# Decoder layer on eight cores: one up projection and B's LayerNorm quadrants moved in the schedule, and B's x issued behind the first weights

**Profiler page.** The page is one execution under the profiler, slowest core; times in us unless marked ns, Lnnn a source line. Parts: engine busy times, 40 slices in busy tenths (PEclk is TensorE's granted clock), DMA queues, the critical chain, the costliest instruction groups (busy, mean ns, idle before and its releaser), DMA issues.

```text
span 2325.2 us, 32989 instructions; the slowest of 8 cores (2316.1 to 2325.2 us)
## 1 busy us (share of the span) xinstructions
PE 2234.0 (96%) x11706; PEld 1055.7 (45%) x11706; DVE 908.6 (39%) x1402; ACT 641.3 (28%) x1093; POOL 382.0 (16%) x429
## 2 busy tenths in 40 slices
PE   4999999999999999899999999999999999989997
PEld 1444455444444445444444445544444444544443
DVE  4222535422542144623362225642245224554215
ACT  4101245203330135421241013440224012442012
POOL 1420045000000006400000001800000000450000
PEclk9999999999999999999999999999999999999999
DMA  9779468896532131231252122232125211222211
GB/s 165 156 143 194 81 133 165 179 178 135 161 135 94 57 109 47 85 128 65 87 172 86 66 85 93 80 98 98 53 85 174 98 53 64 101 80 78 100 50 73
DMA packets 132302, 248.85 MB, mean 107 GB/s; under 512 B 38064, under 2 KB 93872, under 8 KB 117296
## 3 DMA queue, kind: packets, MB, share of 16 engines
q0 software_dynamic: 67504, 159.92, 28.3%
q1 hardware_dynamic: 64640, 86.83, 11.8%
HBM read 222.04 MB, written 60.85 MB: 122 GB/s over the span
## 4 chain that ended last, share of the span: by engine, by line
PE 83%; DVE 5%; ACT 4%; issue 3%; DMA 3%; SPq 2%; DVEq 0%; ACTq 0%; POOL 0%; POOLq 0%
PE bank L606 44%; PE bank L619 25%; PE bank L630 4%; PE bank L694 2%; PE bank L668 2%; PE bank L593 2%; SPq L1213 2%; PE bank L639 1%; DVE h_sb L881 1%; PE bank L689 1%; ACT ub L796 1%; DMA wr<-ffn_w_up 1%; DVE sqsum L866 1%; DVE x_sb L981 1%; DMA wr<-ffn_w_gate 1%
## 5 line engine op out<-in xcount | busy, mean ns | idle before, releaser
L606 PE MATMUL bank<-h_sb,wr 128*128 128x512 bf16 x5376 | 1172.0, 380 | 12.9 <-DMA wr<-ffn_w_gate 9.8
L606 PEld LDWEIGHTS bank<-h_sb,wr 128*128 128x128 bf16 x5376 | 526.5, 98 | 649.5 <-issue 21.0
L619 PE MATMUL bank<-actT_sb,wr 128*128 128x512 bf16 x2816 | 611.8, 379 | 0.0
L908 DVE TENSOR_TENSOR actT_sb<-bank,tmpf 128x512 bf16<-128x512 f32 x352 | 241.7, 691 | 821.9 <-PE bank L606 743.4
L737 ACT ACTIVATE tmpf<-bank 128x512 f32<-128x512 f32 (+1 forms) x374 | 213.2, 573 | 1125.5 <-PE bank L606 1102.8
L619 PEld LDWEIGHTS bank<-actT_sb,wr 128*128 128x128 bf16 x2816 | 275.4, 98 | 330.0
L920 DVE SCALAR_TENSOR_TENSOR x_sb<-bank,x_sb 128x512 f32<-128x512 f32 (+1 forms) x272 | 179.3, 662 | 335.7 <-PE bank L619 335.4
L714 ACT ACTIVATE sqf<-x_sb 128x512 f32<-128x512 f32 (+1 forms) x272 | 162.1, 605 | 318.0 <-DVE x_sb L920 215.8
L881 DVE SCALAR_TENSOR_TENSOR h_sb<-x_sb,vecs_sb,stt 128x512 bf16<-128x512 f32 x192 | 142.7, 814 | 31.8 <-ACT stt L729 31.8
L1023 POOL TENSOR_TENSOR actT_sb<-actT_sb 128x262 f32<-128x262 f32 (+4 forms) x136 | 120.8, 888 | 59.9 <-ACT actT_sb L751 28.6
L1013 POOL DMA_DIRECT2D wr<-keep_d x48 | 26.2, 545 | 569.6 <-PE bank L606 567.4
(11 more groups left out here) (87 smaller groups left out, 903.5 us busy)
## 6 DMA issues: line engine op xcount, KB each, us to landing
wr<-keep_g POOLq DMA_DIRECT2D x24, 1024.0 KB, 6.6
wr<-keep_u POOLq DMA_DIRECT2D x24, 1024.0 KB, 8.1
wr<-keep_d POOLq DMA_DIRECT2D x24, 1024.0 KB, 5.8
x_sb<-xT SPq DMA_DIRECT2D x64, 256.0 KB, 10.3
outT<-x_sb SPq DMA_DIRECT2D x64, 256.0 KB, 4.7
wr<-keep_g POOLq DMA_DIRECT2D x12, 768.0 KB, 6.3
wr<-keep_u POOLq DMA_DIRECT2D x12, 768.0 KB, 8.1
wr<-keep_d POOLq DMA_DIRECT2D x24, 384.0 KB, 5.1
```

What stands on the lines that cost most here:

```text
L606: ins = t.matmul(ps[:, 0:n], lhsT=w[:, k, fi * 128:(fi + 1) * 128], rhs=h_of(s)[:, k, :], start=(k == 0), stop=(k == KC - 1))
L619: ins = t.matmul(ps[:, 0:n], lhsT=w[:, fl % 8, dl * 128:(dl + 1) * 128], rhs=act_of(s)[:, fl, :], start=(fl == 0), stop=(fl == FCH - 1))
L908: v.tensor_tensor(out=act_of(s)[:, fl, :], in0=bank[b][:, 0:n], in1=tmpf[k % NTMP][:, 0:n], op=ALU.mult).then_inc(bank_free[b], 1)
```

**Starting point.**

| | before |
|---|---|
| two timed runs | 2366.97 and 2747.09 us (median 2557.03) |
| profiled execution, time | 2326.76 us |
| its span, slowest core | 2325.2 us (cores: 2316.1 to 2325.2) |
| mean granted TensorE clock, each core | 0.991 to 0.993 |
| TensorE busy | 2234.0 us, 96% |
| VectorE, ScalarE, GpSimd busy | 39%, 28%, 16% |
| chain that ended last | TensorE 83%, VectorE 5%, ScalarE 4%, issue 3%, DMA 3%, SyncE's queue 2% |
| mean of a Silu that evicts a gate (L737) | 573 ns, 374 of them |

**Task.**

```
x = x + 0.5 * swiglu(rmsnorm(x, ffn1_norm), ffn1_w_gate, ffn1_w_up, ffn1_w_down)
h = rmsnorm(x, mix_norm)
a, g, p = split(h @ w_in)                      # 512 + 512 + 512 columns
u = causal_depthwise_conv(a * sigmoid(g), conv_dw, conv_dw_b)      # width 31
u = silu(layernorm(u, conv_ln_g, conv_ln_b))
conv_out = u @ conv_pw
pool_out = multiscale_pool(p, pool_w, pool_scale)   # trailing means over 2, 4, 8, 16, minus the token
x = x + concat(conv_out, pool_out) @ w_out
x = x + 0.5 * swiglu(rmsnorm(x, ffn2_norm), ffn2_w_gate, ffn2_w_up, ffn2_w_down)
return rmsnorm(x, final_norm)
# swiglu(h) = (silu(h @ w_gate) * (h @ w_up)) @ w_down
# x: (4, 8192, 1024) float32; d_ff = 2816
```

**Change tried.** Two things change in the lists that the engines follow. In the second FFN of every tile the hooks of B move one up step ahead: each LayerNorm quadrant behind A's up steps 0, 1 and 2 in place of 1, 2 and 3, B's output projections behind step 4 in place of 5, and B's norm and `h` behind step 5 in place of 6. So five of A's first eight up steps stand ahead of the projections, and three behind, two of them behind B's norm. And in the first tile SyncE waits for the first piece of the gate and of the up weights before it issues the mask, the positions and B's x.

```diff
--- before.py
+++ after.py
@@ -216,11 +216,11 @@
         wo_b.append(("sq", j, 2, B, KC - 1, KC))
         if j + 1 < nt:
             wo_b.append(("load", j + 1, A))
-        hooks = {("up", A, 1): [("lnq", j, B, 0), ("yr", j, B, 0)],
-                 ("up", A, 2): [("lnq", j, B, 1), ("yr", j, B, 1)],
-                 ("up", A, 3): [("lnq", j, B, 2), ("yr", j, B, 2), ("lnq", j, B, 3), ("yr", j, B, 3)],
-                 ("up", A, 5): wo_b,
-                 ("up", A, 6): [("norm", j, 2, B), ("h", j, 2, B)],
+        hooks = {("up", A, 0): [("lnq", j, B, 0), ("yr", j, B, 0)],
+                 ("up", A, 1): [("lnq", j, B, 1), ("yr", j, B, 1)],
+                 ("up", A, 2): [("lnq", j, B, 2), ("yr", j, B, 2), ("lnq", j, B, 3), ("yr", j, B, 3)],
+                 ("up", A, 4): wo_b,
+                 ("up", A, 5): [("norm", j, 2, B), ("h", j, 2, B)],
                  ("down", B, 0): [("norm", j, 3, A)], ("down", B, 1): [("out", j, A)]}
         if j + 1 < nt:
 
@@ -1166,6 +1166,9 @@
                     e.dma_start(out=plf, in_=plT_d).then_inc(c_pl, 16)
                     continue
                 if j == 0 and s == B:
+
+                    for i in range(2):
+                        need.wait_ge(w_first[i][0], 16)
                     e.dma_start(out=mask, in_=mask_d).then_inc(c_mask, 16)
                     e.dma_start(out=posb[:], in_=pos_d).then_inc(c_pos, 16)
                 if j > 0 and s == A:
```

**Estimate beforehand.** It took TensorE, busy for 96% of the span, to bound the kernel: 2326.8 us plus about 12 for four tiles less 2 at the start gives 2337 us, 8 times in 10 between 2319 and 2375.

**Effect.** Run time went up by 0.65%.

| | before | after |
|---|---|---|
| time, median | 2330.26 us (all 10 runs, from 2326.63) | 2342.82 us (11 runs, 2340.69 to 2345.91) |
| ratio | | 1.0065, 95% interval 1.0053 to 1.0076 |
| profiled execution, span of the slowest core | 2325.2 us | 2343.1 us |
| mean span of the eight cores | 2321.9 us | 2337.9 us |
| mean granted TensorE clock, each core | 0.991 to 0.993 | 0.986 to 0.988 |

The change makes the kernel 0.65% slower, about 15 us. The two times of before that stand ahead of the prediction, 2366.97 and 2747.09 us, are both of disturbed executions; the others of that kernel lie at 2327 to 2332 us or, disturbed as well, above 2500, and the ratio is that of the undisturbed ones alone.

What follows compares the result with a forecast made beforehand.

Steps and rivals of the forecast that it cites:

- mechanism for the tiles: Before B's output projections in each of four tiles: one up projection less ahead lengthens TensorE's wait for y, 2.9 us a tile.
- the start: First tile: first weights land some 7 us sooner, B's x about 3 us later; 2 us off in all.
- the longer low clock: After the wait for y in a tile: TensorE's low clock may last a little longer, say 0.4 us.
- the wait's own size: TensorE's wait for y: arrives 3.5 us sooner, quadrants start 0.6 us earlier, so it grows by 2.9 us.
- The 0.39 us: Before B's first gate: the only idle time the moved up projection can fill behind the statistics, 0.39 us.
- The strongest way to a slower end: Late banks delay y's evictions, 6 us a tile, and late weights cost 25 us in the first tile: 2376 us.
- Banks that come free late: In each tile, banks opened by the reserved projections come free late and delay y's evictions, 6 us a tile.
- the late weights: First tile, in the slower case: first weights that arrive late cost another 25 us.

**Why the prediction named the right place and made it too small.**

The kernel became 15 us slower (ratio 1.0065, interval 1.0053 to 1.0076). The prediction had said 10 us, from 2326.8 to 2337 us, and 2342.8 was measured. Its range of 2319 to 2375 us holds the time, and no change by over 2% came, as it said. Its mechanism for the tiles was right; two terms of its sum were not: the start, taken as 2 us less, showed no gain by itself (0.7 us more on cores 0 to 3), and the longer low clock, taken as 0.4 us a tile, measured 0.9. That is 2.7 and 2 us, about the 5 us that the sum lacks.

**The main cause, shown.** In each tile TensorE waits for `y`, the LayerNorm output of half-tile B, before B's output projections, and the change takes one of six up steps away from in front of that wait. `y` comes 0.56 us sooner, TensorE 3.45 us sooner, so the wait grew from 3.35 to 6.2 us. With the schedule half of the change alone the kernel took 1.0077 of the time before (1.0056 to 1.0098; 13.8 us on cores 0 to 3), and with the start half alone 0.9993 (0.9983 to 1.0003). When B's projections read another tile and waited for nothing, six and five up steps ahead took 0.9914 and 0.9929 of the time before, with intervals that overlap: within that noise the order costs only through the wait.

**Right: the wait's own size.** The prediction took 3.5 us for the up step less 0.6 us for one eviction that the quadrants no longer stand behind, 2.9 us. Traces of both kernels give 6.21 - 3.33 = 2.88 us in the last tile. The 0.39 us that TensorE had waited before B's first gate is gone, as it had counted.

**Too small: the low clock behind the wait.** It allowed 0.4 us a tile. The 16 matmuls behind the wait took 5.02 us before and 5.94 after, 0.9 us more. In the rows of one such place the clock stayed at 0.50 (1.2 GHz) for 2.7 us of matmuls before, and for 5.3 after. The Trainium skill, TensorE: Matmul & The Clock Gate, Part 1, says that the half-rate clock is the default and that activity releases it. The traces agree: after 6.2 us without a matmul the clock was at 0.50 when work came back in the place shown, and in none of the 31 places read did the 16 matmuls run at full pace. With it the sum of a tile is 2.9 + 0.9 - 0.4 = 3.4 us, 14 us for four; the distances between waits grew by 3.1 to 3.7 us.

**Failed: the start.** The change also holds the loads of B's x behind the first weights, and the prediction took 2 us off for it, on the ground that these weights would come some 7 us sooner and B's x about 3 us later. The first up step did start 7.6 us sooner on the slowest core, but took 8.64 us in place of 5.52, since its first matmuls followed the pieces of `h`, 0.66 us apart. B's x came 9 us later (all of it at 34.1 us in place of 24.8). That did not delay B's norm, which came at 35.4 us in place of 38.9 (means of eight cores); it delayed the other pieces of the first weights, which GpSimd issues only behind B's x. The prediction had the second up step wait for them; the steps behind it waited too, and the halo's up steps, which follow, began at 68.5 us in place of 65.5, or at 66.4 with this half of the change alone. On the chip the start alone gave 0.9993, that is 4 us less to 0.7 us more, and 0.7 us more by the mean span of cores 0 to 3, so a gain of 2 us isn't excluded, but none is seen. In the two traces of the whole change the first tile up to its wait for B's `y` is 2.5 us longer: 3.0 us at the halo's up steps less the 0.56 us by which `y` comes sooner. This stretch moved by -3.9 to +12.7 us between the two traces on single cores; how much of the 2.5 us is the change stays open.

**The reason of the start, in part open.** With the other weight pieces issued at once, ahead of the wait for B's x, the wait for weights vanished, B's norm came at 41.4 us in place of 35.9, and the kernel took 1.0022 of the time before (1.0009 to 1.0035). In that order, and in the kernel before, the DMA engines were busy throughout the first 40 us (a share of 1.03 and 1.11 on core 4), so there the loads look like the limit. With the change the share was 0.74, and 0.14 from 19 to 22 us: the wait of SyncE gives the first weights the engines for themselves and then leaves them nearly idle until B's x is issued. No run removes both the crowding and this gap, so that the loads bound the start is argued and not shown. The Trainium skill, DMA: Bandwidth & Descriptors, Queues, rings and completion order, says that a DMA engine takes packets in turn from the queues that have work. The traces agree as far as they show it: a first gate piece without B's x beside it was there by 18.6 us, and one beside B's x at 26.2 us.

**The strongest way to a slower end did not come.** Banks that come free late did not delay `y`, which came 0.56 us sooner, and the late weights cost no 25 us in the first tile.

**What the two schedule parts do apart.** The quadrants one step sooner with six up steps still ahead took 0.9979 of the time before (0.9967 to 0.9991), 5 us less. The prediction had priced that part at 0.6 us a tile; it was 0.8, some 3 us for four. The rest is again the clock: with a wait of 2.3 us the 16 matmuls behind it ran at 2.4 GHz throughout in 15 of 32 places, against 5 of 32 in the kernel before, and took 0.5 us less as a mean.

**What to carry to other kernels.**

Work that stands ahead of a wait covers it only if what is waited for does not depend on that work: moving one unit of it behind the wait adds the whole unit to the wait, and it pays only where it fills idle time of the same size behind (here 0.39 us for 3.45). Price a wait of the matmul engine with the low clock that follows, from rows of a shorter and a longer wait. At a start, an early first matmul is no gain in itself; look at when the last of the loads has landed, and whether a wait that puts one load ahead of another leaves the DMA engines idle.

**What the runs showed of the hardware that I had not expected.**

- The cost of the low clock rises with the wait. Behind waits of 2.3 us the 16 matmuls took 4.50 us as a mean, behind 3.35 us 5.02 (4.91 with the start half of the change alone), behind 6.2 us 5.94 (5.93 with the schedule half alone), and 3.6 us with no wait. A single place is one or another: with 2.3 us the matmuls kept full pace in 15 of 32.
- The very first up step, begun at 18.6 us in place of 26.2, took 8.64 us in place of 5.52. Its weight loads show the pace: 0.66 us apart while VectorE makes `h`, then 0.43 us, the pitch of the low clock, though the rows of granted clock say 1.00 in that stretch. So 3.1 of the 7.6 us were given back within the step. Why the matmuls kept that pace is not shown.

```profile
18.59 0.10 PEld L606 LDWEIGHTS bank<-h_sb,wr 128*128 128x128 bf16 x1 [3.05 <-issue]
19.25 0.10 PEld L606 LDWEIGHTS bank<-h_sb,wr 128*128 128x128 bf16 x1 [0.56 <-issue]
...
24.92 0.15 PEld L606 LDWEIGHTS bank<-h_sb,wr 128*128 128x128 bf16 x1 [0.27 <-issue]
25.35 0.15 PEld L606 LDWEIGHTS bank<-h_sb,wr 128*128 128x128 bf16 x1 [0.28 <-issue]
```

These are lines of the timeline of the kernel after, core 4, for the weight loads alone.
